# Hybrid mLSTM / RG-LRU block: order of the first loads, a halved first weight block and a later gate product

### What is the reference?

```python
def hybrid_mixer(h, ...):
    z = h @ w_in                     # q, k, v, o (512 each), 8 gate columns, rx, rgate (512 each)
    if_pre = z[..., 2048:2056] + ml_b_if
    ht = mlstm_chunkwise(q, k, v, if_pre[..., :4], if_pre[..., 4:])
    y_ml = sigmoid(o) * _rms(ht) * ml_norm_g
    xc = causal_depthwise_conv(rx, rg_conv_w, rg_conv_b)
    y_rg = _rms(rg_lru(xc, ...) * gelu(rgate)) * rg_norm_g
    return concatenate([y_ml, y_rg]) @ w_out

def reference(x, ...):
    h = x
    for l in range(2):
        h = h + hybrid_mixer(rmsnorm(h, norm_mix_g[l]), w_in[l], ...)
        u = rmsnorm(h, norm_ffn_g[l])
        h = h + (swiglu(u, ...) if l == 0 else moe_swiglu(u, moe_w_router, ...))
    return rmsnorm(h, norm_final_g)
```

### What was edited?

In the first layer, only x and the mixer's gain row are loaded ahead of weight blocks 0 and 1. The gate columns of layer one come behind block 1, the other parameter rows behind block 2, the gate columns of layer two and the router behind block 5. Block 0 is split into high and low by column halves, the first half ahead of `u_hi` and `u_lo`. The gate product comes behind unit 0, and `small_back` behind unit 1, in both layers. The identity and epsilon are made first. Loads of GpSimd wait for the first casts. Warming matmuls are added at the start and taken away ahead of the gate product.

```diff
+        column_half = lambda t, c: t[:, :].rearrange("p (k n) -> p k n", k=KD)[:, :, c * P:(c + 1) * P]
...
-        small_cols = lambda i: small_raw[:, i * KD * E:(i + 1) * KD * E].rearrange("p (k n) -> p k n", k=KD)
+        small_at = lambda i: (i + 2) % 3 * KD * E
+        small_cols = lambda i: small_raw[:, small_at(i):small_at(i) + KD * E].rearrange("p (k n) -> p k n", k=KD)
+        SMALL0 = small_at(0)
...
@@ -350,18 +356,25 @@
             def mixer(l, base):
                 for j in range(MIX_UNITS + OUT_UNITS):
                     load(base + j, mix_cols(l, j), KD if j < MIX_UNITS else 2)
+                    if l == 0 and j == 1:
+                        sp.dma_start(small_cols(0), deep(w_in[0])[:, :, 4 * ML:4 * ML + 2 * H]).then_inc(small_loaded, 16)
+                    if l == 0 and j == 2:
+                        param_rows(PARAMS[1:], rest_rows_loaded)
+                    if l == 0 and j == 5:
+                        sp.dma_start(small_cols(1), deep(w_in[1])[:, :, 4 * ML:4 * ML + 2 * H]).then_inc(rest_small_loaded, 16)
+                        sp.dma_start(small_cols(LAYERS), deep(moe_w_router[0])).then_inc(rest_small_loaded, 16)
 
             for t in range(TT):
                 sp.dma_start(resid[:, t, :], x_v[:, t, :]).then_inc(x_loaded[t], 16)
 
-            at = 0
-            for _, src, n in PARAMS:
-                flat = src.rearrange("l j c -> (l j c)") if len(src.shape) == 3 else src.rearrange("l c -> (l c)")
-                sp.dma_start(prow[at:at + LAYERS * n, :], flat.rearrange("(k p) -> k p", p=P)).then_inc(rows_loaded, 16)
-                at += LAYERS * n
-            for l in range(LAYERS):
-                sp.dma_start(small_cols(l), deep(w_in[l])[:, :, 4 * ML:4 * ML + 2 * H]).then_inc(small_loaded, 16)
-            sp.dma_start(small_cols(LAYERS), deep(moe_w_router[0])).then_inc(small_loaded, 16)
+            def param_rows(params, signal):
+
+                for name, src, n in params:
+                    at = FIRST[name][0]
+                    flat = src.rearrange("l j c -> (l j c)") if len(src.shape) == 3 else src.rearrange("l c -> (l c)")
+                    sp.dma_start(prow[at:at + LAYERS * n, :], flat.rearrange("(k p) -> k p", p=P)).then_inc(signal, 16)
+
+            param_rows(PARAMS[:1], rows_loaded)
             mixer(0, MIX0)
...
+            g.memset(eps_c, EPS)
+            pool_own.after(pool, g.memset(ident[:, :], 0.0))
+            g.affine_select(out=ident[:, :], in_=ident[:, :], compare_op=ALU.not_equal, fill=1.0, base=0, pattern=[[-1, P]],
+                            channel_multiplier=1).then_inc(first_consts, 1)
             g.memset(block_a[:, :, :], 0.0).then_inc(block_zero, 1)
             g.memset(block_x[:, :, :], 0.0).then_inc(block_zero, 1)
-            g.memset(ident[:, :], 0.0)
...
                    allow_small_or_imprecise_dtypes=True).then_inc(consts_s, 1)
 
+            pool.wait_ge(hi_done, 1)
             for l in range(LAYERS):
                 pool.dma_start(if_bias[:, l, :], ml_b_if[l].partition_broadcast(P)).then_inc(bias_loaded, 16)
             pool.wait_ge(block_zero, 2)
+            pool.wait_ge(hi_done, 3)
             load_blocks(pool, 0)
...
                     if m == 0:
                         act.wait_ge(x_loaded[t], 16)
                         if t == 0:
-                            act.wait_ge(consts_s, 1)
-                        std_tile(t)
+                            act.wait_ge(first_consts, 1)
+                        act_own.after(act, a.activation(xn[:, t, :], resid[:, t, :], ACT.Square, scale=float(D) ** -0.5,
+                                                        accum_out=msq[:, t, 0]))
+                        a.activation(std[:, t:t + 1], msq[:, t, 0], ACT.Sqrt, bias=eps_c).then_inc(std_ready, 1)
                     else:
...
                     norm_std(0)
-                    act.wait_ge(small_loaded, 16 * (LAYERS + 1))
-                    act.wait_ge(small_zero, 1)
-                    a.copy(small_hi[:, :], small_raw[:, :]).then_inc(small_hi_s, 1)
+                    act.wait_ge(loaded[raw_of(base)], 16)
+                    a.copy(column_half(w_hi[pair(base)], 0), column_half(raw[raw_of(base)], 0)).then_inc(first_hi, 1)
                     norm_hi(0, 0, "mix")
-                    hi(base)
+                    a.copy(column_half(w_hi[pair(base)], 1), column_half(raw[raw_of(base)], 1)).then_inc(hi_done, 1)
                     hi(base + 1)
+                    act.wait_ge(small_loaded, 16)
+                    a.copy(small_hi[:, SMALL0:], small_raw[:, SMALL0:]).then_inc(small_hi_s, 1)
                 else:
                     hi(base + 1)
...
-
+                evac(1)
                 act.wait_ge(nabs_s, l + 1)
                 a.activation(e_f, nabs, ACT.Exp).then_inc(ef_s, 1)
+                hi(base + 5)
                 act.wait_ge(lamn_s, l + 1)
                 a.activation(lam_e, lam_n, ACT.Exp).then_inc(lame_s, 1)
-                for j in range(1, 5):
+                for j in range(2, 5):
                     evac(j)
                     hi(base + j + 4)
...
             ffn_step(FFN0, 0, 0, 0, 0, False)
+            act.wait_ge(rest_small_loaded, 32)
+            a.copy(small_hi[:, 0:SMALL0], small_raw[:, 0:SMALL0]).then_inc(small_hi_s, 1)
...
                 if l == 0:
                     for t in range(TT):
                         norm_tile(0, t)
+                    dve.wait_ge(first_hi, 1)
+                    v.tensor_tensor(column_half(w_lo[pair(base)], 0), column_half(raw[raw_of(base)], 0),
+                                    column_half(w_hi[pair(base)], 0).bitcast(F32), ALU.subtract).then_inc(first_lo, 1)
+                    norm_lo(0, 0, "mix")
+                    dve.wait_ge(hi_done, 1)
+                    v.tensor_tensor(column_half(w_lo[pair(base)], 1), column_half(raw[raw_of(base)], 1),
+                                    column_half(w_hi[pair(base)], 1).bitcast(F32), ALU.subtract).then_inc(lo_done, 1)
+                    lo(base + 1)
                     dve.wait_ge(small_hi_s, 1)
-                    v.tensor_tensor(small_lo[:, :], small_raw[:, :], small_hi[:, :].bitcast(F32),
+                    v.tensor_tensor(small_lo[:, SMALL0:], small_raw[:, SMALL0:], small_hi[:, SMALL0:].bitcast(F32),
                                     ALU.subtract).then_inc(small_lo_s, 1)
-                    norm_lo(0, 0, "mix")
-                    lo(base)
                 else:
                     norm_lo(2 * l, l, "mix")
-                lo(base + 1)
+                    lo(base + 1)
+                lo(base + 2)
                 transpose_small(l + 1)
-                lo(base + 2)
                 lo(base + 3)
+                if l == 0:
+                    dve.wait_ge(rows_T, 2)
+                    v.tensor_copy(pcol[:, LAYERS * KD:], ps[:, 6, LAYERS * KD:PROWS]).then_inc(pcol_s, 1)
+                    dve.wait_ge(pcol_s, 2)
...
-            v.tensor_copy(pcol[:, :], ps[:, 4, 0:PROWS]).then_inc(pcol_s, 1)
+            v.tensor_copy(pcol[:, 0:LAYERS * KD], ps[:, 3, 0:LAYERS * KD]).then_inc(pcol_s, 1)
...
+            dve.wait_ge(small_hi_s, 2)
+            v.tensor_tensor(small_lo[:, 0:SMALL0], small_raw[:, 0:SMALL0], small_hi[:, 0:SMALL0].bitcast(F32),
+                            ALU.subtract).then_inc(small_lo_s, 1)
...
                 for t in range(TT):
-                    if m > 0 and t == 1:
+                    if t == 1:
                         keep_warm(7, 6)
...
-                keep_warm(3, 6)
+                if m == 3:
+                    keep_warm(3, 6)
...
-                    c = (which * KD + k) * E
+                    c = small_at(which) + k * E
...
-            def by_column(n, bank, extra=0, norm=None):
-
-
-                ready(n, extra)
+            def by_column(n, bank, extra=0, norm=None, by_half=False):
+
+
+                if by_half:
+                    pe.wait_ge(first_lo, 1)
+                else:
+                    ready(n, extra)
                 w = split(n, KD)
                 for c in range(2):
+                    if by_half and c == 1:
+                        ready(n)
                     for k in range(KD):
                         if norm is not None and c == 0 and k % 2 == 0:
                             pe.wait_ge(u_lo_s, 4 * norm + k // 2 + 1)
                         ins = triple(ps[:, bank, c * S:(c + 1) * S], lambda a: u_[a][:, k, :],
                                      lambda a: w(a)[:, k, c * P:(c + 1) * P], k == 0, k == KD - 1, False)
                 ins.then_inc(used, 1)
+
+            def all_rows_T():
+
+                pe.wait_ge(rest_rows_loaded, 16 * (len(PARAMS) - 1))
+                T.transpose(ps[:, 6, 0:PROWS], prow[0:PROWS, :], ident[0:PROWS, 0:PROWS]).then_inc(rows_T, 1)
...
             def mixer(l, base):
                 norm_T(2 * l)
-                if l == 0:
-                    pe.wait_ge(small_lo_s, 1)
-                small_product(l, 2 * l)
 
                 def unit(j):
```

(30 more changed lines are left out.)

### What does the profiler show before the change?

How to read it: one execution, slowest core, us unless ns; L and a number is a source line. 1 busy time by engine, 2 the same in 40 slices (tenths; PEclk the granted TensorE clock), 3 DMA queues, 4 the chain that set the end, 5 groups by cost and what they waited for, 6 DMA issues and landing times.

```text
span 1423.2 us, 20387 instructions
## 1 busy us (share of the span) xinstructions
PE 1388.5 (98%) x7473; PEld 1197.1 (84%) x7473; DVE 1144.5 (80%) x938; ACT 953.7 (67%) x825; POOL 60.0 (4%) x79
## 2 busy tenths in 40 slices
PE   6999999999999999999999999999999999999996
PEld 6997999999997788888888888888888888888885
DVE  5786444447776989988988988898898898889887
ACT  5475434445654777777777777777777777777775
POOL 2011000000000200000000000000000000002000
PEclk9999999999999999999999999999999999999999
DMA  9735555655325899999999999999999999999992
GB/s 280 250 109 189 184 181 192 195 192 160 114 98 197 308 337 397 392 395 392 362 395 377 369 391 387 373 368 395 376 371 394 371 371 386 391 371 389 394 396 107
DMA packets 210232, 437.48 MB, mean 307 GB/s; under 512 B 10792, under 2 KB 58000, under 8 KB 210192
## 3 DMA queue, kind: packets, MB, share of 16 engines
q1 hardware_dynamic: 205776, 423.28, 82.1%
q0 software_dynamic: 4416, 13.65, 2.7%
HBM read 429.03 MB, written 7.87 MB: 307 GB/s over the span
## 4 chain that ended last, share of the span: by engine, by line
PE 92%; DVE 3%; ACT 2%; DMA 2%; issue 1%; SPq 0%; ACTq 0%; DVEq 0%
PE ps L1248 87%; PE ps L1552 2%; DVE w_lo L802 1%; DMA raw<-in_moe_w_up 1%; DMA raw<-in_w_in 1%; ACT w_hi L529 1%; ACT xn L551 1%; PE ps L1508 0%; DVE xn L809 0%; PE ps L1499 0%; PE ps L1373 0%; PE ps L1409 0%; PE ps L1383 0%; PE ps L1388 0%; DVE resid L840 0%
## 5 line engine op out<-in xcount | busy, mean ns | idle before, releaser
L802 DVE TENSOR_TENSOR w_lo<-raw,w_hi 128x2048 fp32r<-128x2048 f32 x398 | 910.2, 2290 | 150.0 <-ACT w_hi L529 148.8
L529 ACT CAST w_hi<-raw 128x2048 fp32r<-128x2048 f32 x398 | 760.9, 1915 | 212.2 <-PE ps L1248 198.5
L1248 PE MATMUL ps<-w_hi,u_hi 128*128 128x512 f32 (+1 forms) x1056 | 404.6, 383 | 3.4 <-DVE w_lo L802 2.6
L1248 PE MATMUL ps<-w_lo,u_hi 128*128 128x512 f32 (+1 forms) x1056 | 398.5, 377 | 0.0
L1248 PE MATMUL ps<-w_hi,u_lo 128*128 128x512 f32 (+1 forms) x1056 | 397.6, 377 | 0.0
L1248 PE MATMUL ps<-w_hi 128*128 128x512 f32 x1072 | 332.0, 391 | 0.0
L1248 PEld LDWEIGHTS ps<-w_hi,u_hi 128*128 128x128 f32 x1056 | 198.7, 188 | 41.6 <-DVE w_lo L802 6.0
L1248 PEld LDWEIGHTS ps<-w_hi 128*128 128x128 f32 x1072 | 199.4, 188 | 40.3
L1248 PEld LDWEIGHTS ps<-w_lo,u_hi 128*128 128x128 f32 x1056 | 198.8, 188 | 37.7
L1248 PEld LDWEIGHTS ps<-w_hi,u_lo 128*128 128x128 f32 x1056 | 199.0, 188 | 35.0
L1248 PE MATMUL ps<-w_lo,w_hi 128*128 128x512 f32 x536 | 208.7, 389 | 0.0
(11 more groups left out here) (275 smaller groups left out, 739.9 us busy)
## 6 DMA issues: line engine op xcount, KB each, us to landing
raw<-in_moe_w_up SPq DMA_DIRECT2D x112, 1024.0 KB, 8.8
raw<-in_moe_w_down SPq DMA_DIRECT2D x111, 1024.0 KB, 7.8
raw<-in_moe_w_gate SPq DMA_DIRECT2D x110, 1024.0 KB, 8.3
raw<-in_w_in SPq DMA_DIRECT2D x24, 1024.0 KB, 8.1
raw<-in_ffn_w_gate SPq DMA_DIRECT2D x11, 1024.0 KB, 5.3
raw<-in_ffn_w_up SPq DMA_DIRECT2D x11, 1024.0 KB, 5.5
raw<-in_ffn_w_down SPq DMA_DIRECT2D x11, 1024.0 KB, 5.0
raw<-in_w_out SPq DMA_DIRECT2D x8, 1024.0 KB, 4.9
```

The lines of the kernel that those rows point to most:

```text
L529: a.copy(w_hi[pair(n)][:, :], raw[raw_of(n)][:, :]).then_inc(hi_done, 1)
L802: v.tensor_tensor(w_lo[pair(n)][:, :], raw[raw_of(n)][:, :], w_hi[pair(n)][:, :].bitcast(F32), ALU.subtract).then_inc(lo_done, 1)
L1248: ins = T.matmul(out_ap, lhsT, rhs, start=first and n == 0, stop=final and n == PASSES - 1)
```

### What were the times without the change?

| what | value |
|---|---|
| median of 3 runs | 1425.36 us (1423.91 to 1427.14) |
| profiled execution | 1424.77 us, its span 1423.2 us |
| TensorE busy (matmul) | 1388.5 us, 98% of the span |
| VectorE, ScalarE busy | 1144.5 us (80%), 953.7 us (67%) |
| the chain that ended last | TensorE 92%, VectorE 3%, ScalarE 2%, DMA 2%, issue 1% |
| one low subtraction, one high cast of a block | 2290 ns, 1915 ns |

### What was expected?

TensorE was taken as the bound from 21.41 us through the first mixer; about 8.0 us saved at the start less 1.3 given back made about 6.7, less a little for clock: 1418.8 us, range 1416.0 to 1422.0.

### Faster or slower?

About level: a run takes 0.33% less time than it did.

The changed kernel takes 1420.75 us (median of 9 runs, 1419.19 to 1422.03), the kernel before 1425.55 us in the same runs: a ratio of 0.9967, 95% interval [0.9959, 0.9975], 4.8 us less. The profiled execution took 1419.19 us, its span is 1417.6 us where it was 1423.2.

What follows compares the result with a forecast made beforehand.

Steps and rivals of the forecast that it cites:

- The step that failed: Block 0's load: issued at 7.53 us behind eight parameter rows and three small loads, landing 9.58 us later; issued near 2.4 after.
- The norm as the pace: Start of layer one: x ready near 8.2 us, u_lo done near 13.9, second column half near 15, unit 0 ending near 17.9.
- The clock: Block 0's product: its first 3.44 us run at granted clock 0.51; without them 5.8 us instead of 7.5.
- The time given back: Gates to chunk-end copy: VectorE has 24.9 us of work, TensorE 24.1, so TensorE waits some 0.7 us in each layer.
- layer two wins nothing and pays its wait: Layer two: unit 0 is paced by u_lo as the small product was, so nothing won; TensorE waits some 0.7 us.
- The term that was mis-sized: Start of layer one: unit 0 and the small product end near 21 us against 28.9, about 8 us saved.
- The way to slower: VectorE chain from the gates bounds by 4 us or more in both layers, clock falls, blocks 2 and 3 delayed: near 1430 us; slower 0.02.

Runs made afterwards that it cites:

- the short series: The changed kernel with the series inside log1p cut from six terms to one, in both calls of both layers: 1420.08 us, ratio 0.9964.

### Why was the prediction right in its time and wrong in its main reason?

**The time.** The forecast was 1418.8 us, 1416.0 to 1422.0, and faster; 1420.75 us were measured, 4.8 us less than before where 6.7 were forecast.

**The main cause.** The gain comes from holding GpSimd's loads back until the first casts are done. Put alone into the kernel before, that took it to 1420.51 us, a ratio of 0.9970 [0.9959, 0.9981]; the whole change has 0.9967 [0.9959, 0.9975]. The whole change without it has 0.9999 [0.9989, 1.0009]; there it is block 1 that comes late, 15.0 us from issue to landing instead of 10.1. (Within the whole change the new order of SyncE's loads is needed as well, see below; that order alone in the kernel before was not run.) In the kernel before, GpSimd issued the gate bias, the recurrence blocks and the head gain from 4.5 us on, and they had 77% of the transfer engines' time between 10 and 12 us, SyncE's queue 20%, at 0.06 MB; with them held it moved 0.75 MB in the same 2 us. The three small loads were already slowed: SyncE's queue moved 1069 packets between 6 and 8 us instead of 2546.

By the Trainium skill, "DMA: Bandwidth & Descriptors", section "SWDGE vs HWDGE vs iDMA", loads issued by GpSimd and by SyncE feed different queues inside the same 16 transfer engines, which take turns between them. The shares here agree in that both queues moved data in the same 2 us and SyncE's rose when GpSimd's was empty; the split of 77% to 20% is only measured, not explained.

**The step that failed.** The prediction laid block 0's landing at 17.1 us to SyncE's queue alone: it was issued at 7.53 us, behind eight rows and three small loads. It spoke neither of GpSimd's loads nor of the two waits that the diff puts before them. With nothing but those waits added to the kernel before, the same SyncE order issued block 0 at 6.77 us and it landed 5.8 us later, not 9.58; the changed kernel with SyncE's old order had 6.78 and 5.68. Of the 7.45 us by which the change brings the landing forward (17.11 to 9.66), SyncE's order is 2.8 (12.46 to 9.66); the other 4.6 came with GpSimd's loads held, 3.9 of it in the transfer and 0.75 in an earlier issue.

**The norm as the pace.** The prediction had the norm set the pace once block 0 lands at 8.5 to 9 us, with `u_lo` done near 13.9 and unit 0 near 17.9. It landed at 9.66, and the chain runs on from it: cast of the first half 1.05 us, its low part 1.22, `u_lo` 3.14, the second half's low part 1.14, to 16.31 us. Putting the first half ahead of `u_hi` and `u_lo` ties them to the transfer. `u_lo` was done at 15.12, the second half ready at 16.3 where 15 was forecast, and unit 0 ended near 19.3. So unit 1 ended at 28.04 us against 34.98, 6.9 us won where about 8 were forecast; and `small_back` and a new transposition of parameter rows, 0.3 us of TensorE, now follow that point.

**The clock.** That unit 0's 7.50 us held about 1.7 us of half clock was right: with GpSimd's loads held in the kernel before it took 6.01 us at a granted clock of 1.00, 1.5 us less. The added warming matmuls (on the identity, their result unused) have no part in it: without them the kernel took 1420.13 us. What goes with the clock is how long TensorE is idle ahead of the first long row of matmuls. It was idle 3.3 us in the kernel before, and then ran at 0.51; 0.8 us with GpSimd's loads held, and then at 1.00. In the changed kernel with GpSimd's loads free it was idle 2.2 us ahead of the gate product, and 0.50 followed from 24 to 26 us. In the changed kernel with block 0 cast and subtracted whole instead of by halves it was idle 5.3 us, ran at 0.50 to 24 us, and the kernel took 1427.84 us. The Trainium skill, "TensorE: Matmul & The Clock Gate", section "What's actually happening", says that the clock follows how busy TensorE has been recently; these rows agree.

**The time given back.** The forecast had VectorE need 24.9 us from the gates to the chunk-end copy, against 24.1 us of TensorE's work, a wait of 0.7 us in each layer. This step held: VectorE's stretch runs from 28.45 to 53.07 us, 24.6 us, and with the series inside log1p cut from six terms to one the waits vanished and 0.72 and 0.65 us came back. It also stood that layer two wins nothing and pays its wait: from the first layer's q-k product to the second's took 308.55 us instead of 307.95.

**The sum.** 6.9 us won at unit 1; 5.8 left at the first layer's q-k product (59.18 to 53.36); 5.2 at the second layer's (367.13 to 361.91); 4.8 in the median. The term that was mis-sized is the first: forecast 8.0, measured 6.6 once the 0.3 us of moved work is taken off. And 6.6 is the figure of an execution with a quick start of TensorE, the fastest of nine (1419.19 us; the median is 1420.75): another execution with the same instructions up to there ended unit 1 at 29.4 us, 1.4 later, which would leave 5.2, by estimate. So part of the 2.1 us between 6.9 and 4.8 may be luck of that execution and not a loss.

**The way to slower.** The forecast's strongest rival, the VectorE chain as the bound by 4 us or more in both layers with the clock falling, didn't come: the waits are 0.7 us and the clock stays at 1.00.

**What the rest of the change is worth.** Nothing that can be measured. In its profiled execution it wins 2.9 us at unit 1 over the held loads alone (30.9 to 28.0) and keeps 1.2 at the second layer's q-k product (363.07 to 361.91), since the later gates cost two waits and some small work. But that execution had the quick start; 1.4 us later would leave 1.5 at unit 1 and nothing at the second layer, by estimate, and the medians, 1420.51 and 1420.75 us, and ratios, 0.9970 and 0.9967, don't tell the two kernels apart. SyncE's new order is needed to come even: with the old one, all else changed, unit 1 ended at 30.8 us, no earlier than with the held loads alone, the price of the later gates was still paid, and the kernel took 1424.03 us, 0.9996 [0.9987, 1.0006] of the kernel before. What stays open: which of GpSimd's three kinds of loads does the harm, what SyncE's new order brings alone, and whether early loads with the gates in their old place would keep more; none of these was tried.

### What carries over to other kernels?

Before a late first transfer is laid to the order of its own queue, look at every queue that moves data in the same microseconds: two waits on another engine's loads were worth as much as a rearranged start. A step moved behind a unit shortens the row of work that hangs on it: count that row against what TensorE has left to do before it needs the result. Work that is put behind a transfer waits for it: here `u_hi` and `u_lo` began only after block 0 had landed at 9.66 us and its first half was cast; whether leaving them ahead of the first half, with the halves kept, would pay was not tried.

### What did the runs show of the hardware that was not expected?

Warming matmuls and transposes at the start can run at about half pace under a granted clock of 1.00. Two executions of kernels that are the same up to this point, by TensorE's timeline, the first with the short series, the second the changed kernel:

```profile
6.30 2.08 PE L1300 MATMUL ps<-ident 128*128 128x128 f32 x8
8.16 1.91 PE L1312 MATMUL ps<-ident,xn 128*128 128x128 f32 x8
```

```profile
6.31 1.16 PE L1300 MATMUL ps<-ident 128*128 128x128 f32 x8
7.63 1.09 PE L1312 MATMUL ps<-ident,xn 128*128 128x128 f32 x8 [0.16 <-DVE xn L831]
```

Both stretches, 6 to 10 us, are listed with a granted clock of 1.00:

```profile
6.00:10.00 4.00, 3.92 (x18) 3.88 (x19) 1.92 (x5) 1.57 (x4) 0.00 (x0) 1.00 1.04 343
```

```profile
6.00:10.00 4.00, 3.69 (x30) 3.47 (x31) 1.92 (x5) 1.71 (x5) 0.00 (x0) 1.00 1.03 352
```

Of the five profiled executions with added warming, four had these eight warming matmuls at 2.08 us and only the changed kernel's had them at 1.16. Behind the slow ones the second tile's transposes were late, and `u_hi` began at 12.12 us with the short series; it began at 10.63 in the changed kernel and at 10.41 without the added warming, where TensorE had only the sixteen transposes to do (3.68 us). The slower start moved the first `small_back` from 28.06 to 29.41 us, 1.35 us, as much as many of the effects looked for here. So marks inside one trace, as the 24.58 us above, say more than the place of a mark alone.
